# A two-layer backbone kernel: GpSimd's share of the splits, norms and taps goes to VectorE, and the narrow projections become three products of 130 columns

## The chip, the cores and the metric

The kernel runs on all 8 cores of one Trainium2 chip. The cores do not talk to each other: each computes its own 128 of the 1024 latent tokens, with the neighbouring tokens it needs computed again. The metric is the device time of the slowest core in microseconds (us). TensorE multiplies matrices, VectorE (DVE), ScalarE (ACT) and GpSimd (POOL) work elementwise, and SyncE (SP) issues the loads.

## The reference

Two layers. Layer 0 mixes tokens with a Conformer convolution, layer 1 with windowed grouped-query attention; each is followed by a gated feed-forward block (FFN) with a 3-wide convolution. All of it is float32.

```python
# layer 0
a, gt = split(h @ w_in + b_in)
z = a * sigmoid(gt)
z = depthwise_conv(z, dw_w, dw_b)          # 31 taps, along the tokens
z = silu(layer_norm(z, ln_g, ln_b))
y = z @ w_out + b_out
# layer 1
y = softmax over (window of +-128 tokens, 256 context tokens, a sink) with rotary q and k, then @ w_o
# both layers
h = h + g1 * rms_norm(y, g)
f = conv_ffn(rms_norm(h, g) * (1 + sc2) + sh2, w_up, conv_w, conv_b, w_down)   # FFN_DIM 2816
h = h + g2 * rms_norm(f, g)
```

## The kernel before

**Precision.** Channels lie on the 128 partitions in 8 tiles, tokens along the free axis. Each float32 operand is split in a high part (rounded to fp32r by ScalarE) and a low part (the rest, by a subtraction), and a product is made of three: high weight by high input, low weight by high input, high weight by low input.

**Units.** The work on TensorE is a list of units (`plan`), each one 128-column block of a weight matrix: 16 `glu`, 16 `cm` (8 blocks in two column parts), `up0`/`down0` (the FFN of layer 0), 12 `qkv`, 8 `wo`, then 22 rounds of two `up1` and one `down1` (the FFN of layer 1). The weights of a unit are loaded by SyncE into a raw slot, ScalarE writes their high part (L712), and the low part is written by GpSimd (L546) or by VectorE (L1073), as the unit's `lo` says: all of `glu`, half of `cm`, the first `up0` and parts of `down0`, `qkv` and `wo` are GpSimd's. High parts are made three units ahead (`SPLIT`), seven in the last FFN. Every engine goes through its own hand-written program in order; semaphores alone tie them.

**Wide and narrow units.** Layer 0 is computed for 644 to 676 columns, as 24 matmuls per half of the columns (`unit`, L1491). The queries, `wo` and `up1` need 130 columns only (`narrow_unit`). There, high and low input stand beside each other, so that one matmul of 260 columns has both: per tile one with the high weight (L1520) and one with the low weight (L1521), 16 in all. The two halves of the result lie beside each other in PSUM and are added by VectorE (`join_halves`, L1343) into SBUF, from where ScalarE and VectorE go on. `down1` has 16 matmuls of 256 columns in the same manner (L1782).

**The convolution of layer 0.** For each of 8 tiles k, 31 taps over 676 columns. VectorE has two chains, even and odd (L1193, opened at L1195), for most of them. `POOL_TAPS` (59 of the 248) go another way: ScalarE makes the products (L812), GpSimd adds them (L614, L617), and VectorE adds GpSimd's sum (L1200) before it adds its two chains (L1207, L1208). GpSimd also multiplies the two halves of `glu` into `zp` (L639, L640, L643), the input of the convolution.

**Joins.** Between blocks stands a join: the squares of y are summed, root and reciprocal follow (L735, L1082), y is scaled and h updated (L1123), squares of h are summed on TensorE (L1530), and the next input is scaled, shifted and split into high and low. The 8 tiles go even to VectorE, odd to GpSimd; for an odd tile ScalarE has two passes (L750 and L756), for an even tile one (L742). A join is cut into steps 0 to 4 that stand between the units of the block before or after it (`JOIN_STEPS`), so the steps and the splits of the units share the queues of VectorE and ScalarE.

Of the kernel before, what the change touches and what calls it, by code (L numbers as in the profile page):

```python
# [14 lines left out]
ALU = mybir.AluOpType  # L15
ACT = mybir.ActivationFunctionType
# [54 lines left out]
H_SUMS_AT = [3, 2, 3, 2]  # L71
Z_RING = 8
# [7 lines left out]
POOL_TAPS = [2, 7, 8, 8, 8, 8, 8, 10]  # L80

LN_EARLY = 5

WO_SPLITS_AT = 6
TAP_LIST = [(k, t) for k in range(KT) for t in range(POOL_TAPS[k])]

# [18 lines left out]
def plan():  # L105

    units = []
    for i in range(KT):
        units += [dict(name="glu", i=i, j=j, nt=KT, out="act", lo="pool") for j in range(2)]
    for part in range(2):  # L110
        units += [dict(name="cm", n=n, part=part, nt=KT, out="act", lo="pool" if part == 0 and n < SPLIT or n % 2 else "dve") for n in range(KT)]
    done = 0
    for g, fs in enumerate(GROUPS):
        upto = fs.stop + (1 if g < LAST else 0)
        for e, (f, part) in enumerate(PASSES):
            if done <= f < upto:
                units += [dict(name="up0", e=e, f=f, j=j, part=part, nt=KT, out="dve", lo="pool" if part == 0 else "dve") for j in range(2)]
        done = upto
        for part in range(2) if g == LAST else [None]:
            units += [dict(name="down0", g=g, n=n, part=part, nt=len(fs), out="act" if g == 0 else "dve",  # L120
                           lo="pool" if part == 1 and n % 2 else "dve") for n in range(KT)]
    for t in range(12):
        units.append(dict(name="qkv", t=t, nt=KT, out="narrow" if t < KT else "act", lo="pool" if t % 2 else "dve"))
    units += [dict(name="wo", n=n, nt=KT, out="narrow", lo="pool" if n % 2 else "dve") for n in range(KT)]
    for f in range(FT + 2):
        if f < FT:
            units += [dict(name="up1", f=f, j=j, nt=KT, out="narrow", lo="dve") for j in range(2)]
        if f >= 2:
            units.append(dict(name="down1", f=f - 2, nt=KT, out=None, lo="dve"))
    counts = dict(act=0, dve=0, narrow=0)  # L130
    lo_counts = dict(dve=0, pool=0)
# [4 lines left out]
    for u, x in enumerate(units):  # L136
        x["u"] = u
        at.setdefault(x["name"], u)
        lo_counts[x["lo"]] += 1
        x["lo_count"] = lo_counts[x["lo"]]  # L140
# [3 lines left out]
        if x["out"]:  # L144
# [3 lines left out]
            n_banks = 2 if x.get("part") is None and x["out"] != "narrow" else 1  # L148
# [41 lines left out]


def adds_by(q):

    return sum(1 for _, t in TAP_LIST[:q] if t)

# [22 lines left out]
def backbone(nc, xg, xh, wstream, adastream, vec, consts, bconsts, edges, rope, out):  # L218
    with ExitStack() as ctx:
# [58 lines left out]
        pool_sum = [sb(f"pool_sum{j}", [P, CONV_N], F32, rC + 2720 * (2 + j)) for j in range(2)]  # L278
# [29 lines left out]
        u1 = [[cg[i][:, 2 * P + 160 * j:2 * P + 160 * j + NQT] for i in range(2)] for j in range(2)]  # L308
# [26 lines left out]
        hi_ready, lo_dve, lo_pool = sem("hi_ready"), sem("lo_dve"), sem("lo_pool")  # L335
        unit_done, out_act, narrow_out = sem("unit_done"), sem("out_act"), sem("narrow_out")
# [43 lines left out]
        def wait_lo(eng, u):  # L380

            x = UNITS[u]
            eng.wait_ge(lo_pool if x["lo"] == "pool" else lo_dve, x["lo_count"])

        def wait_out(eng, u):

            x = UNITS[u]
            if x["out"] == "narrow":
                eng.wait_ge(narrow_out, x["out_count"])
            elif x["name"] == "up0":  # L390
                eng.wait_ge(val_tap if x["j"] else gate_tap, 2 * x["e"] + 2)
            elif x["name"] == "down0" and x["g"]:
# [4 lines left out]
        def tap_product(q):  # L397

            return (tot, inv)[q % 2][:, 0:CONV_N]

        def taps_at(u):

            k, j = u // 2 - 1, u % 2
            if k < 0:
                return range(0)
            first, n = sum(POOL_TAPS[:k]), POOL_TAPS[k]
            return range(first + n // 2 * j, first + (n if j or k == KT - 1 else n // 2))
# [129 lines left out]
        def _(pool):  # L537
            TT, TS, STT = nc.gpsimd.tensor_tensor, nc.gpsimd.tensor_scalar, nc.gpsimd.scalar_tensor_tensor

            def split(u):  # L540
                if u >= N_UNITS or UNITS[u]["lo"] != "pool":
                    return
                raw, _, _ = raw_of(u)
                nt, (hi, lo) = UNITS[u]["nt"], parts_of(u)
                pool.wait_ge(hi_ready, u + 1)
                TT(lo[:, 0:nt], raw[:, 0:nt], hi[:, 0:nt].bitcast(F32), ALU.subtract).then_inc(lo_pool, 1)  # L546

            def normalise(x, count):

                lo, hi = x["cols"]  # L550
                for k in range(1, KT, 2):
                    pool.wait_ge(inverted, count)
                    TT(x["t"][:, k, lo:hi], x["h"][:, k, lo:hi], inv[:, lo:hi], ALU.mult).then_inc(normed_pool, 1)

            def low(x, k):

                lo, hi = x["cols"]
                pool.wait_ge(in_hi, KT * input_at(x) + k + 1)
                TT(x["lo"][:, k, lo:hi], x["t"][:, k, lo:hi], x["hi"][:, k, lo:hi].bitcast(F32), ALU.subtract).then_inc(lo_odd, 1)

            def mask(x):
# [3 lines left out]
                pool.wait_ge(lo_even, done // 2)  # L565
                pool.wait_ge(lo_odd, done // 2)
# [11 lines left out]
            def join_step(x, m):  # L578

                lo, hi = x["cols"]  # L580
                if m == 0 and x is joins[1]:

                    pool.wait_ge(unit_done, AT["up0"])
                    nc.gpsimd.memset(a_both[:, 0, 0:KT:2, W_LAT:M:C0 + CTX - W_LAT].bitcast(F32), 0.0)
                    nc.gpsimd.memset(a_both[:, 1, 0:KT:2, W_LAT:M:C0 + CTX - W_LAT].bitcast(F32), 0.0)
                if m == 0:
                    for k in range(1, KT, 2):
                        pool.wait_ge(inverted, inverted_at(x, 0))
                        TT(x["y"][:, k, lo:hi], x["y"][:, k, lo:hi], inv[:, lo:hi], ALU.mult).then_inc(scaled_pool, 1)
                elif m == 2:  # L590
                    normalise(x, inverted_at(x, 1))
                elif m > 2:
                    for k in (4 * m - 11, 4 * m - 9):
                        low(x, k)
                    if m == 4 and (x["pre"][1] or x is own_join):
                        mask(x)

            def beside(x, m):
                for step in steps_of(x, m):
                    join_step(x, step)  # L600

            def taps(which):

                for q in which:
                    k, t = TAP_LIST[q]
                    if t == 0:
                        continue
                    acc = pool_sum[k % 2]
                    pool.wait_ge(act_tap, q + 1)
                    if t == 1:  # L610
                        if k >= 2:

                            pool.wait_ge(conv_done, k - 1)
                        TT(acc[:], tap_product(q - 1), tap_product(q), ALU.add).then_inc(pool_tap, 1)  # L614
                    else:
                        pool.wait_ge(pool_tap, adds_by(q))
                        TT(acc[:], acc[:], tap_product(q), ALU.add).then_inc(pool_tap, 1)  # L617
# [3 lines left out]
            normalise(first_norm, 1)  # L621
# [3 lines left out]
            pool.wait_ge(pads_set, 1)  # L625
            for u in range(SPLIT):
                split(u)
            for k in range(1, KT, 2):
                low(first_norm, k)
            for x in units_of("glu"):  # L630
                u, i = x["u"], x["i"]
                if u:
                    split(u + SPLIT - 1)
                if x["j"] == 0:
                    taps(taps_at(u))
                    continue
# [1272 lines left out]
```

## Time and profile before

| what | value |
|---|---|
| median of 2 runs | 1335.42 us (1305.09 and 1365.75) |
| profiled execution | 1305.4 us |
| its span, slowest core (6) | 1303.3 us |
| busy: PE, DVE, ACT, POOL | 1077.1, 885.3, 565.0, 364.9 us |
| mean granted TensorE clock | 0.908 of full speed |

The span runs from the first to the last instruction of the slowest core; the profiled execution's own time is 2.1 us more. The profile gives for each engine its instructions with start, duration and what ended the idle time before them. L with a number is a line of the kernel before. "x4" behind a row means that four like instructions were merged in it, and its duration is then theirs together.

### The profile page before, as it was taken

What the parts mean: (1) busy time and instruction counts of PE and PEld (TensorE: products, weight loads), DVE (VectorE), ACT (ScalarE), POOL (GpSimd) and SP (SyncE); (2) the same over time, 40 slices, a digit from 0 to 9 for tenths busy, and PEclk for the clock granted to TensorE, in tenths of its full rate; (3) what the DMA queues carried; (4) which work ended last, traced back from release to release, by engine and by line L of the source; (5) the groups of instructions that cost most, each with busy time, mean ns of one, the idle gap of its engine ahead of it and who ended that gap; (6) DMA issues with size and microseconds to landing.
All of it is one profiled execution on the core that took longest, in us unless ns stands there. A gap on an engine that the chain in (4) does not pass through costs nothing.

```text
span 1303.3 us, 18464 instructions; the slowest of 8 cores (1300.4 to 1303.3 us)
## 1 busy us (share of the span) xinstructions
PE 1077.1 (83%) x7434; PEld 1001.8 (77%) x7434; DVE 885.3 (68%) x1174; ACT 565.0 (43%) x958; POOL 364.9 (28%) x244
## 2 busy tenths in 40 slices
PE   3599995654259869999999999999975878769996
PEld 2488884542149859999999999999964866669995
DVE  0658999999987788552255524555688553479997
ACT  2533443223056656432233312333436365466673
POOL 0528996666235642000000000000353222220000
PEclk9699997776569899999999999999987989869998
DMA  9968984530004214312222222223331150348870
GB/s 290 321 203 281 285 278 131 181 114 16 0 1 146 97 51 144 114 57 89 66 81 65 70 87 71 66 80 97 114 110 49 49 179 31 114 130 254 251 240 17
DMA packets 38180, 163.57 MB, mean 126 GB/s; under 512 B 4304, under 2 KB 5584, under 8 KB 31696
## 3 DMA queue, kind: packets, MB, share of 16 engines
q1 hardware_dynamic: 38096, 162.40, 39.2%
q8 instruction: 59, 0.97, 0.3%
q14 instruction: 25, 0.20, 0.1%
HBM read 161.86 MB, written 0.52 MB: 125 GB/s over the span
## 4 chain that ended last, share of the span: by engine, by line
PE 53%; DVE 33%; ACT 5%; issue 3%; DMA 2%; POOL 2%; SPq 1%; POOLq 0%; DVEq 0%; ACTq 0%
PE PS L1491 39%; DVE odd L1193 8%; DVE even L1193 7%; PE PS L1520 3%; PE PS L1521 3%; PE PS L1782 3%; DMA ada_slot<-adastream 2%; DVE inv L1082 2%; POOL w_lo L546 1%; ACT w_hi L712 1%; DVE h L1123 1%; DVE y L1151 1%; DVE a_both L1140 1%; PE PS L1530 1%; DVE T L1131 1%
## 5 line engine op out<-in xcount | busy, mean ns | idle before, releaser
L1491 PE MATMUL PS<-a_both,w_hi 128*128 128x324 f32 (+1 forms) x1792 | 372.6, 317 | 24.3 <-POOL w_lo L546 13.9
L1491 PEld LDWEIGHTS PS<-a_both,w_hi 128*128 128x128 f32 x1792 | 299.7, 193 | 28.7 <-POOL w_lo L546 15.2
L546 POOL TENSOR_TENSOR w_lo<-raw,w_hi 128x1024 fp32r<-128x1024 f32 x48 | 134.6, 2809 | 545.3 <-ACT w_hi L712 545.2
L1491 PE MATMUL PS<-a_both,w_lo 128*128 128x324 f32 (+1 forms) x896 | 233.9, 317 | 0.0
L1073 DVE TENSOR_TENSOR w_lo<-raw,w_hi 128x1024 fp32r<-128x1024 f32 (+1 forms) x118 | 146.0, 1237 | 92.5 <-ACT w_hi L712 92.4
L712 ACT ACTIVATE w_hi<-raw 128x1024 fp32r<-128x1024 f32 (+1 forms) x166 | 171.1, 1037 | 46.8 <-PE PS L1491 46.6
L1491 PEld LDWEIGHTS PS<-a_both,w_lo 128*128 128x128 f32 x896 | 160.0, 192 | 0.3
L1193 DVE SCALAR_TENSOR_TENSOR odd<-zp,vec_sb,odd 128x676 f32<-128x676 f32 x83 | 129.7, 1562 | 0.0
L1193 DVE SCALAR_TENSOR_TENSOR even<-zp,vec_sb,even 128x676 f32<-128x676 f32 x90 | 120.6, 1340 | 0.0
L1491 PE MATMUL PS<-z_hi,w_hi 128*128 128x322 f32 x352 | 93.2, 317 | 6.1 <-POOL w_lo L546 4.5
L1491 PE MATMUL PS<-z_hi,w_lo 128*128 128x322 f32 x352 | 92.3, 315 | 0.0
L1491 PE MATMUL PS<-z_lo,w_hi 128*128 128x322 f32 x352 | 87.3, 314 | 0.4 <-DVE z_lo L1295 0.4
L1491 PE MATMUL PS<-g_hi,w_hi 128*128 128x338 f32 x256 | 65.5, 339 | 8.6 <-ACT g_hi L742 8.6
L1491 PEld LDWEIGHTS PS<-z_hi,w_hi 128*128 128x128 f32 x352 | 63.3, 193 | 6.8 <-POOL w_lo L546 4.8
L1565 PEld LDWEIGHTS PS<-vec_sb,ada_row 128*128 128x128 f32 x192 | 29.2, 215 | 50.9 <-issue 48.0
L1520 PE MATMUL PS<-n_both,w_hi 128*128 128x260 f32 x216 | 57.6, 301 | 12.4 <-POOL n_both L575 8.9
L812 ACT ACTIVATE inv<-zp,vec_sb 128x676 f32<-128x676 f32 x29 | 25.4, 876 | 97.2 <-POOL pool_sum L614 60.8
L1283 DVE SCALAR_TENSOR_TENSOR cg<-PS,vec_sb,cg 128x644 f32<-128x644 f32 (+1 forms) x26 | 20.4, 783 | 67.6 <-ACT cg L901 66.2
L1491 PEld LDWEIGHTS PS<-z_hi,w_lo 128*128 128x128 f32 x352 | 63.3, 193 | 0.2
L1491 PE MATMUL PS<-g_hi,w_lo 128*128 128x338 f32 x256 | 63.2, 330 | 0.0
L1491 PEld LDWEIGHTS PS<-z_lo,w_hi 128*128 128x128 f32 x352 | 61.7, 192 | 0.7 <-DVE z_lo L1295 0.7
L1491 PE MATMUL PS<-g_lo,w_hi 128*128 128x338 f32 x256 | 59.6, 325 | 2.9 <-DVE g_lo L1140 2.9
(257 smaller groups left out, 2145.8 us busy)
## 6 DMA issues: line engine op xcount, KB each, us to landing
raw<-wstream SPq DMA_DIRECT2D x186, 512.0 KB, 4.1
ada_slot<-adastream SPq DMA_DIRECT2D x43, 1024.0 KB, 8.0
raw<-wstream SPq DMA_DIRECT2D x16, 448.0 KB, 3.2
ada_early<-adastream SPq DMA_DIRECT2D x5, 1024.0 KB, 22.4
xin<-xg SPq DMA_DIRECT2D x1, 2704.0 KB, 13.7
h<-xh SPq DMA_DIRECT2D x1, 2584.0 KB, 36.4
out<-y SPq DMA_DIRECT2D x4, 128.0 KB, 1.9
vec_sb<-vec SPq DMA_DIRECT2D x1, 421.5 KB, 3.7
```

The costliest lines, as they stand in the source:

```text
L546: TT(lo[:, 0:nt], raw[:, 0:nt], hi[:, 0:nt].bitcast(F32), ALU.subtract).then_inc(lo_pool, 1)
L712: A(parts_of(u)[0][:, 0:nt], raw[:, 0:nt], ACT.Copy).then_inc(hi_ready, 1)
L812: A(tap_product(q), zp[:, k, 1 + t:1 + t + CONV_N], ACT.Identity, scale=col("dw_w", k * CW + t), bias=col("dw_b", k) if t == 0 else 0.0).t ...
L1073: TT(lo[:, 0:nt], raw[:, 0:nt], hi[:, 0:nt].bitcast(F32), ALU.subtract).then_inc(lo_dve, 1)
L1082: last = nc.vector.reciprocal(inv[:, lo:hi], tot[:, lo:hi])
L1193: STT(acc[:], src, tap, acc[:], ALU.mult, ALU.add).then_inc(done, 1)
L1283: STT(dst, PS[:, b:b + parts, 0:HALF], col("cw0", tap), dst, ALU.mult, ALU.add).then_inc(done, 1)
L1491: last = MM(PS[:, b + i, 0:n], w[:, k, :], mv(k)[:, c:c + n], start=start, stop=stop)
L1520: MM(to, w_high[:, k, :], both(k), start=(k == 0), stop=False)
L1521: last = MM(to, w_low[:, k, :], both(k), start=False, stop=(k == KT - 1))
L1565: last = MM(ada_sums(l, f, f + 1), ada_row[:, g % 2, r * P:(r + 1) * P], vec_sb[:, VEC["pick"][0]:VEC["pick"][0] + 2], start=True, stop=True)
L1782: last = MM(last_sums(n), w[:, n, :], z1_both[:, f], start=(f == 0 and part == 0 and n % 2 == 0), stop=(f == FT - 1 and part == 1), skip_g ...
```

## The change

- Every low part of a weight is made by VectorE; the semaphores `lo_dve` and `lo_pool` become one, `lo_ready`.
- Every norm, scaling and low part of the inputs is made by VectorE for all 8 tiles; ScalarE has one pass per tile (`high`) instead of two for the odd ones.
- The convolution has all 31 taps on VectorE's two chains; ScalarE's products, GpSimd's sums and the addition of its sum are gone. Between the taps VectorE makes two splits (after 3 and 7 pairs of taps) and the next `zp` (after 11).
- GpSimd keeps the edge masks, pads and the scaling of the probabilities.
- Narrow units go through `unit` with 130 columns: 24 matmuls instead of 16. ScalarE copies the result of queries and `wo` out of PSUM; for `up1` both engines read PSUM directly. `down1` multiplies the low weight by the high input only (128 columns).

```diff
@@ plan
-        units += [dict(name="glu", i=i, j=j, nt=KT, out="act", lo="pool") for j in range(2)]
+        units += [dict(name="glu", i=i, j=j, nt=KT, out="act") for j in range(2)]
-            units += [dict(name="up1", f=f, j=j, nt=KT, out="narrow", lo="dve") for j in range(2)]
+            units += [dict(name="up1", f=f, j=j, nt=KT, out="dve", thin=True) for j in range(2)]
...
@@ scalar
-    def shift_even(x, k):
-        act.wait_ge(normed_dve, 4 * (1 + x["s"]) + k // 2 + 1)
+    def high(x, k):
+        act.wait_ge(normed, KT * (1 + x["s"]) + k + 1)
         layer, at_m = x["pre"]
         for lo, hi, cnd in x["segs"]:
             last = A(x["hi"][:, k, lo:hi], x["t"][:, k, lo:hi], ACT.Identity, bias=mod[layer][:, cnd, at_m + k:at_m + k + 1])
         last.then_inc(in_hi, 1)
-    def modulate_odd(x, k): ...
-    def high_odd(x, k): ...
...
@@ vector
             def split(u):
-                if u >= N_UNITS or UNITS[u]["lo"] != "dve":
+                if u >= N_UNITS:
                     return
...
                 if m == 0:
                     invert(rooted_at(x, 0), x["segs"])
                     dve.wait_ge(inverted, inverted_at(x, 0))
-                    for k in range(0, KT, 2):
-                        TT(x["y"][:, k, lo:hi], x["y"][:, k, lo:hi], inv[:, lo:hi], ALU.mult).then_inc(scaled_dve, 1)
-                    for k in range(KT):
-                        update(x, k)
+                    for k in range(KT + 1):
+                        if k < KT:
+                            TT(x["y"][:, k, lo:hi], x["y"][:, k, lo:hi], inv[:, lo:hi], ALU.mult).then_inc(scaled, 1)
+                        if k:
+                            update(x, k - 1)
...
+            for u in range(SPLIT):
+                split(u)
+            for k in range(KT + 2):
+                if k < KT:
+                    scaled_input(first_norm, k)
+                if k > 1:
+                    low(first_norm, k - 2)
+            def z_product(i):
+                wait_out(dve, 2 * i + 1)
+                TT(zp[:, i, 0:G_LAT], lin[i % 2][:, 0:G_LAT], gate[i % 2][:, 0:G_LAT], ALU.mult)
+                TT(zp[:, i, ZP_C:ZP_C + CTX], lin[i % 2][:, G_LAT:G], gate[i % 2][:, G_LAT:G], ALU.mult).then_inc(z_mul, 1)
+                dve.wait_ge(z_mul, i + 1)
+                ends = ...
+                TT(ends, ends, z_edge, ALU.mult).then_inc(z_ready, 1)
+            def between_taps(k, i):
+                if i in SPLITS_BETWEEN:
+                    u = 2 * k + SPLIT + 2 + SPLITS_BETWEEN.index(i)
+                    if u < AT["cm"] + SPLIT:
+                        split(u)
+                elif i == PRODUCT_BETWEEN and k + 1 < KT:
+                    z_product(k + 1)
+            split(SPLIT)
+            split(SPLIT + 1)
+            dve.wait_ge(pads_set, 1)
+            z_product(0)
...
-                chains = (("even", even, range(begin, CW, 2), dw_even), ("odd", odd, range(begin + 1, CW, 2), dw_odd))
+                chains = (("even", even, range(0, CW, 2), dw_even), ("odd", odd, range(1, CW, 2), dw_odd))
                 dve.wait_ge(z_ready, k + 1)
                 for i in range(len(chains[0][2])):
+                    between_taps(k, i)
...
-                TT(odd[:], odd[:], pool_sum[k % 2][:], ALU.add).then_inc(dw_odd, 1)
...
@@ tensor
-                narrow_unit(x, lambda k: a_both[:, :, k, Q0:Q0 + NQT], prepared(5) if t == 0 else ())
+                unit(x, lambda k: a_hi[:, k], lambda k: a_lo[:, k], [(Q0, NQT)], prepared(5) if t == 0 else None)
...
-                    narrow_unit(x, lambda k: n_both[:, k])
+                    unit(x, lambda k: n_hi[:, k], lambda k: n_lo[:, k], [(0, NQT)])
...
-                for part, w in enumerate((w_high, w_low)):
-                    for n in range(KT):
-                        last = MM(last_sums(n), w[:, n, :], z1_both[:, f], start=(f == 0 and part == 0 and n % 2 == 0),
-                                  stop=(f == FT - 1 and part == 1), skip_group_check=True)
+                for n in range(KT):
+                    MM(last_sums(n), w_high[:, n, :], z1_both[:, f], start=(f == 0 and n % 2 == 0), stop=False, skip_group_check=True)
+                    last = MM(last_sums(n)[:, 0], w_low[:, n, :], z1_hi[:, f], start=False, stop=(f == FT - 1), skip_group_check=True)
```

## Rows read from the trace of the kernel before

**Rows 1.** The page: shares of the chain that ended last, by engine.
```profile
PE 53%; DVE 33%; ACT 5%; issue 3%; DMA 2%; POOL 2%; SPq 1%; POOLq 0%; DVEq 0%; ACTq 0%
```
**Rows 2.** Stretches: window, its length, busy us of PE, PEld, DVE, ACT, POOL; clock, DMA.
```profile
84.00:364.00 280.00, 192.22 (x1453) 158.08 (x1452) 272.82 (x217) 89.49 (x132) 182.96 (x87) 0.81 0.51 163
...
530.00:930.00 400.00, 396.99 (x2631) 396.04 (x2630) 179.79 (x198) 127.78 (x157) 3.33 (x2) 1.00 0.26 80
930.00:1050.00 120.00, 90.19 (x535) 83.91 (x535) 93.92 (x160) 57.40 (x118) 44.34 (x35) 0.90 0.20 65
...
1154.00:1280.00 126.00, 124.65 (x1004) 123.17 (x1005) 115.18 (x219) 84.75 (x140) 0.24 (x1) 0.98 0.67 212
```
**Rows 3.** One line (L1193): count, duration in ns as min/median/max, first and last start.
```profile
L1193 DVE SCALAR_TENSOR_TENSOR odd<-zp,vec_sb,odd x83: 907/914/3060, 85.5 to 360.5; 128x676 f32<-128x676 f32 x83
```
**Rows 4.** Groups by shape: busy us, mean ns of one | idle before, in us.
```profile
L546 POOL TENSOR_TENSOR w_lo<-raw,w_hi 128x1024 fp32r<-128x1024 f32 x48 | 134.6, 2809 | 545.3 <-ACT w_hi L712 545.2
L1193 DVE SCALAR_TENSOR_TENSOR odd<-zp,vec_sb,odd 128x676 f32<-128x676 f32 x83 | 129.7, 1562 | 0.0
L1073 DVE TENSOR_TENSOR w_lo<-raw,w_hi 128x1024 fp32r<-128x1024 f32 x102 | 128.5, 1260 | 65.9 <-ACT w_hi L712 65.7
```
**Rows 5.** Timeline of VectorE in the convolution: start us, us.
```profile
84.23 0.57 DVE L1195 TENSOR_SCALAR odd<-zp,vec_sb 128x676 f32<-128x676 f32 x1
...
351.34 0.91 DVE L1193 SCALAR_TENSOR_TENSOR even<-zp,vec_sb,even 128x676 f32<-128x676 f32 x1
...
361.34 0.91 DVE L1193 SCALAR_TENSOR_TENSOR even<-zp,vec_sb,even 128x676 f32<-128x676 f32 x1
...
363.55 0.42 DVE L1208 TENSOR_TENSOR T<-even,odd 128x256 f32<-128x256 f32 x1
```
**Rows 6.** Timeline of ScalarE: the high parts of weights 4, 5 and 6.
```profile
85.38 1.05 ACT L712 ACTIVATE w_hi<-raw 128x1024 fp32r<-128x1024 f32 x1
...
96.78 1.05 ACT L712 ACTIVATE w_hi<-raw 128x1024 fp32r<-128x1024 f32 x1
...
108.80 1.05 ACT L712 ACTIVATE w_hi<-raw 128x1024 fp32r<-128x1024 f32 x1
```
**Rows 7.** Timeline of VectorE ahead of the first unit.
```profile
50.30 9.41 DVE L1131 SCALAR_TENSOR_TENSOR xin<-xin,mod,inv 128x420 f32<-128x420 f32 x8
```
**Rows 8.** Timeline of TensorE: three units that waited, idle time in brackets.
```profile
487.16 0.64 PE L1491 MATMUL PS<-a_both,w_hi 128*128 128x324 f32 x1 [8.10 <-POOL w_lo L546]
...
958.94 0.64 PE L1491 MATMUL PS<-z_hi,w_hi 128*128 128x322 f32 x1 [4.51 <-POOL w_lo L546]
...
1127.07 0.39 PE L1520 MATMUL PS<-n_both,w_hi 128*128 128x260 f32 x1 [1.41 <-POOL w_lo L546]
```
**Rows 9.** Timeline of VectorE: the updates of h in two joins.
```profile
461.01 7.43 DVE L1123 SCALAR_TENSOR_TENSOR h<-y,mod,h 128x64 f32<-128x64 f32 x16
...
934.97 4.31 DVE L1123 SCALAR_TENSOR_TENSOR h<-y,mod,h 128x323 f32<-128x323 f32 x8
```
**Rows 10.** Timeline of TensorE in the last FFN: down1, then the two up1.
```profile
1274.67 1.19 PE L1782 MATMUL PS<-z_both,more_hi 128*128 128x256 f32 x8
...
1276.66 0.28 PE L1520 MATMUL PS<-n_both,more_hi 128*128 128x260 f32 x1
...
1278.58 0.28 PE L1520 MATMUL PS<-n_both,more_hi 128*128 128x260 f32 x1
```
**Rows 11.** Timeline of TensorE in the scores and the transposes.
```profile
1053.30 0.23 PE L1692 MATMUL PS<-ks,qs_hi 128*128 128x128 f32 x1
1053.36 0.33 PE L1690 MATMUL PS<-ks,qs_lo 128*128 128x256 f32 x1
1053.53 0.28 PE L1691 MATMUL PS<-ks,qs_lo 128*128 128x256 f32 x1
...
1062.03 0.71 PE L1719 MATMUL PS<-cst,prob 128*128 128x128 f32 x5
```
**Rows 12.** Timeline of TensorE at the end: the last but one down1.
```profile
1286.46 2.05 PE L1782 MATMUL PS<-z_both,w_hi 128*128 128x256 f32 x8 [3.55 <-DVE z_both L1295]
```

More of the change, by code:

```diff
@@ L108, in plan @@
     for i in range(KT):
-        units += [dict(name="glu", i=i, j=j, nt=KT, out="act", lo="pool") for j in range(2)]
+        units += [dict(name="glu", i=i, j=j, nt=KT, out="act") for j in range(2)]
     for part in range(2):
-        units += [dict(name="cm", n=n, part=part, nt=KT, out="act", lo="pool" if part == 0 and n < SPLIT or n % 2 else "dve") for n in range(KT)]
+        units += [dict(name="cm", n=n, part=part, nt=KT, out="act") for n in range(KT)]
     done = 0
@@ L146, in plan @@
             x["out_count"] = counts[x["out"]]
-            n_banks = 2 if x.get("part") is None and x["out"] != "narrow" else 1
+            n_banks = 2 if x.get("part") is None and not x.get("thin") else 1
             at_bank = (at_bank + n_banks - 1) // n_banks * n_banks % 4
@@ L537, in _ @@
         def _(pool):
[L538 to L559, printed above, removed]
+            TT, TS = nc.gpsimd.tensor_tensor, nc.gpsimd.tensor_scalar
             def mask(x):
@@ L660, in _ @@
-            ln_scale(0)
-            for k in range(1, KT, 2):
-                ln_low(0, k)
-            ln_scale(1)
-            for x in UNITS[AT["cm"]:AT["wo"]]:
-                u = x["u"]
-                if u > AT["cm"]:
-                    for later in splits_at(u):
-                        split(later)
-                if x["name"] == "cm" and x["part"] == 0:
-                    if 1 <= x["n"] <= 4:
-                        ln_low(1, 2 * x["n"] - 1)
-                elif x["name"] == "cm":
-                    beside(joins[0], x["n"])
-                elif x["name"] == "up0" and x["part"] == 0:
-                    beside(joins[1], 2 * x["f"] + x["j"])
-                elif x["name"] == "down0" and x["part"] == 1:
-                    beside(joins[2], x["n"])
-                elif x["name"] == "qkv" and x["t"] < KT:
-                    beside(joins[3], x["t"])
+            mask(joins[0])
@@ L1233, in ln_scale @@
                 dve.wait_ge(inverted, 2 + part)
-                for k in range(0, KT, 2):
+                for k in range(KT):
                     if part == 0 and k == 4:
@@ L1508, in unit @@
                     last.then_inc(unit_done, 1)
-            def narrow_unit(x, both, fresh=()):
-                u, (w_high, w_low) = x["u"], parts_of(x["u"])
-                wait_lo(pe, u)
-                for before in x["before"]:
-                    wait_out(pe, before)
-                to = PS[:, x["bank"], 0:2 * NQT].rearrange("p (a b) -> p a b", a=2)
-                for k in range(KT):
-                    for wait in fresh:
-                        wait(k)
-                    MM(to, w_high[:, k, :], both(k), start=(k == 0), stop=False)
-                    last = MM(to, w_low[:, k, :], both(k), start=False, stop=(k == KT - 1))
-                last.then_inc(unit_done, 1)
             def ones_sum(tile, waits, w, bank, sem_, n=KT):
```

244 lines of the change are left out of this document (58 added, 186 removed).

## The prediction

> **What bounds the kernel now.** I read the chain of waits first [rows 1]: TensorE holds 53% of it and VectorE 33%, so two engines take turns. Busy time by stretch shows where [rows 2]. From 84 to 364 us, the convolution, VectorE is busy 272.8 of 280 and TensorE waits. From 530 to 930 TensorE is busy 397.0 of 400: nothing the change does to VectorE can be seen there. From 930 to 1050, joins and queries, neither is full. From 1154 to 1280, the last FFN, TensorE is busy 124.6 of 126, with VectorE at 115.2 just below it.
>
> In the convolution one kind of instruction makes up VectorE's time, the tap. Its shortest and its median are 907 and 914 ns, its longest 3060 [rows 3], its mean 1562 [rows 4]. The long ones stand where GpSimd works. After GpSimd has ended, 12 taps follow from 351.34 to 361.34, 0.833 us apart [rows 5]. So a tap costs 0.833 us alone and nearly twice that beside GpSimd's additions and splits; what GpSimd takes off VectorE it makes VectorE pay for. A split is 2.81 us on GpSimd and 1.26 on VectorE [rows 4], some 1.14 from start to start.
>
> **The change part by part.** I sum against the profiled execution, 1305.4 us with a span of 1303.3; the median of the two runs, 1335.42, lies midway between 1305.09 and 1365.75, and the forecast is for an execution like the first.
>
> *Ahead of the first unit.* The scaling of x took 9.41 us of VectorE for 4 of 8 tiles [rows 7], beside GpSimd. Alone a pass of this kind costs its columns plus about 0.16 us: 8 passes in 4.31 us at 323 columns [rows 9] are 0.54 each, so the two of a tile (420 and 256) are about 1.0. Eight tiles, high and low, are 16 us, behind three splits (3.4). The clock of TensorE is low there and the unit waits on the tiles either way: -2 us.
>
> *The convolution.* Per tile of channels, alone: 29 taps at 0.833 and 2 openings at about 0.5 [rows 5] are 25.1; the two final sums 0.9; two splits 2.3; the product into zp 1.1, by the columns of its three passes: 29.2 to 29.4. Its start and its first tile are slower. The split of weight 4 is now ahead of the first product on VectorE, and ScalarE has that high part only at 86.4 (before, the taps began at 83.75); they begin at 88.7. After 3 pairs of taps VectorE reaches the split of weight 5 at 93.0, ready at 97.1 at best, after 7 pairs that of weight 6 at 105.0, ready at 109.2 [rows 6] (each less one tap product ahead of it on ScalarE): 8.3 us of stalls, since those high parts come at TensorE's pace, which the change leaves. From the second tile on TensorE is ahead: two units and their ada products take 23.4 us (85.38 to 108.80 [rows 6]) against 29. Sum: 88.7 + 37.6 + 6 x 29.2 + 25.9 = 327.4, where the last sum ended at 363.9 [rows 5]: -36.5. Bounds: the two stalls twice as long, -28; none, -45.
>
> *Joins of layer 0, to the second part of the FFN.* TensorE waited 8.10 us for a split of GpSimd [rows 8], which stood behind the join. VectorE now has 8 scalings instead of 4, but alone, and the splits too. The update of h at 461 took 7.43 us beside a GpSimd split [rows 9] and is 5.1 alone. Walking both queues I find this order: 8 scalings and updates in 8.4 us (3.3 + 5.1); then ScalarE's root, high parts and SiLU, whose turns are not changed, bound the next splits, so the wait of 8.10 shrinks rather than goes. -4.5, between 0 (VectorE's added work takes all) and -12 (all such waits go).
>
> *930 to 1050.* The wait of 4.51 [rows 8] is bounded by the same ScalarE turn and loses 1.3; in the fourth join and the eight queries VectorE loses GpSimd's company, and ScalarE copies what VectorE added. The narrow products cost more there (below), but TensorE has 30 us idle in this stretch [rows 2]. -7, between 0 and -12.
>
> *530 to 930 and the attention.* Nothing, TensorE being full [rows 2]: VectorE, at 180 of 400 us, has the room for splits. If that cover went, a split is 1.14. In the attention three splits stand together in VectorE's queue instead of two: +1.
>
> *The narrow products.* A unit was 16 matmuls of 260 columns in 1.92 us, 0.120 each [rows 10]. Now it is 24 of 130. Columns alone would be 24 x 0.061, going by the matmul of 128 columns that follows another with the same left operand [rows 11]. But the next one, with another left operand, gives its successor the start only 0.17 us later (1053.36 to 1053.53) instead of 0.12: the pair of 128 and 256 columns takes 0.23, as if 0.12 + 0.11. And five transposes of 128 columns take 0.71 in all, 0.11 apart [rows 11]. I read this as a weight load of 0.109 us that a matmul of 256 columns hides and one of 130 doesn't. So a narrow unit is 24 x 0.109 = 2.62, +0.70. In the last FFN TensorE is full, hence 44 x 0.70 = 30.8; down1 has 8 of 256 and 8 of 128, 8 x (0.12 + 0.109) = 1.83 for 1.99 [rows 10], -0.15 x 20: together +27.8. VectorE's additions of halves go (two in each round), so it is no longer late at the end: the wait of 3.55 goes and with it the low clock behind it (2.05 for eight matmuls against 1.19) [rows 10, 12]: -5. Net +23. Bounds per matmul: 0.061 and, if load and stream added up, 0.169. For `wo`, 8 x 0.70 less two waits for GpSimd's splits, one of 1.41 [rows 8] and a like one: +3. The last join, with all tiles on VectorE: +0.5.
>
> The page "TensorE: Matmul & The Clock Gate" of the Trainium skill (section "Back-to-back issue gap") gives 81 ns per matmul for a stream of load and matmul pairs at 128 columns. By it the term of +23 would be about -12; it is a rival below. The trace speaks for more than 81 here, with its 0.109.
>
> Sum: -2 - 36.5 - 4.5 - 7 + 1 + 23 + 3 + 0.5 = -22.5, a span of 1280.8, a time of 1282.9: **1283 us**, 1.7% less.
>
> **The rivals.**
> *A. Short matmuls hide part of the load.* At 0.081 us a unit is 1.94, as before; the 1248 matmuls of the last FFN and `wo` are 35 us cheaper than I sum: 1248 us. Against it stands the spacing of 0.11 of the transposes, but these are plain float32 and may be bound by their own stream; for it speaks that only the pair of fp32r rows shows the load alone. The page named above states it. At 0.061 VectorE would bind first, near 1240.
> *B. VectorE is late in the convolution more often.* If every tile met the 8.3 us of stalls of the first one, the end would be 58 us later; with half the tiles, 25: 1308. TensorE being ahead from the second tile speaks against more than one or two more: 1296.
> *C. Load and stream add up.* A narrow matmul then takes up to 0.169. Gain turns to none when it takes 18 ns more than I say (22.5/1248, at 0.127), and to more than 2% slower at 0.148. At 0.155 it is 1340. Against it: the pair in rows 11 shows overlap. It is in the last FFN that it decides, as no other engine is near full there.
> *D. GpSimd is not what makes the taps long.* Then 59 more taps at 1.45 us make it over 80 us slower; the run of 12 equal taps refutes it nearly.
>
> **How the numbers follow.** My own case 0.70, A 0.11, B 0.12, C 0.05, D 0.02. My case has its own bounds, 1268 to 1298, from the terms' bounds added as if independent, so a bit under half of it (0.29) lies below 1279, which is 2% under 1305.4 (about what a measurement of this kernel can tell from no change). A adds its 0.11; B is "same" but for 0.01 that is slower. Faster 0.40, same 0.53, slower 0.07. The range 1256 to 1300 leaves out most of A, C, D and the far side of B: 2 in 10.
>
> **What would show it.** VectorE's taps at 0.83 apart throughout, the last conv sum near 327, two stalls on ScalarE's high parts in the first tile and none later. TensorE's starts in a narrow unit 0.109 apart, a unit of 2.6 us, a round of the last FFN at 7.4 us instead of 6.1, with VectorE idle in between. No wait on GpSimd but for the masks. If narrow matmuls start 0.08 apart, A holds; at over 0.127, C. If the convolution ends after 340, the first-tile stalls recur and B holds. If the joins are no shorter, the two terms of -4.5 and -7 are wrong.

## The result, and where the time went

The changed kernel takes 1452.71 us (median of 11 runs, 1444.71 to 1455.84) against 1311.65 for the kernel before; the ratio is 1.108, with a 95% interval of 1.104 to 1.111. I had forecast 1283 us and a range of 1256 to 1300, so forecast and range are both wrong. The profiled execution took 1444.99 us with a span of 1443.2, 139.9 longer than the span before. In many executions of both kernels some cores have a lower granted clock for a while and are 10 us or more longer than the others, so spans and stages of the experiments are taken from a core without that ("an untouched core").

The page of the changed kernel: first the clock of TensorE in 40 slices, then the chain of waits by engine, then three groups (busy us, mean ns of one | idle before them).

```profile
PEclk9799998856999999999999999858985555555556
...
PE 64%; DVE 27%; ACT 3%; DMA 3%; issue 2%; SPq 1%; POOL 0%; DVEq 0%; POOLq 0%; ACTq 0%
...
L1321 PE MATMUL PS<-n_both,w_hi 128*128 128x130 f32 x432 | 138.5, 415 | 11.0 <-POOL n_both L525 10.3
L1321 PEld LDWEIGHTS PS<-n_both,w_hi 128*128 128x128 f32 x432 | 119.5, 333 | 11.3 <-POOL n_both L525 10.5
...
L1321 PE MATMUL PS<-a_both,w_hi 128*128 128x324 f32 (+2 forms) x1920 | 409.7, 322 | 22.4 <-DVE w_lo L892 9.3
```

The chain has moved from 53% to 64% on TensorE ([rows 1] has before). The last ten slices of the clock, from `wo` to the end of the last FFN, stand at 5 or 6 tenths. And the short matmuls (130 columns) last longer in the mean than those of a group of mostly 324 columns, 415 ns against 322, and their weight loads take 333 ns.

The changed kernel by stretch (window, its length, busy us of PE, PEld, DVE, ACT, POOL; clock, DMA share, GB/s), to be laid beside [rows 2]:

```profile
84.00:330.00 246.00, 183.46 (x1432) 156.07 (x1431) 235.27 (x307) 43.65 (x72) 0.00 (x0) 0.87 0.59 185
530.00:853.00 323.00, 323.00 (x2152) 322.80 (x2150) 139.29 (x147) 97.82 (x117) 0.00 (x0) 1.00 0.25 74
886.00:1011.00 125.00, 111.61 (x615) 105.57 (x614) 89.25 (x195) 56.82 (x121) 0.98 (x2) 0.80 0.22 67
1073.00:1115.00 42.00, 41.20 (x192) 41.03 (x192) 11.53 (x21) 13.27 (x33) 0.00 (x0) 0.50 0.29 87
1133.00:1431.00 298.00, 297.93 (x1402) 297.93 (x1403) 108.72 (x191) 92.14 (x150) 0.01 (x1) 0.50 0.29 90
```

The last row is most of the loss. In the last FFN TensorE is busy 297.9 of 298 us, VectorE only 108.7 and ScalarE 92.1: no engine keeps TensorE waiting, and still it runs 1402 matmuls in 298 us, 0.213 us each, at a granted clock of 0.50, which is the lower of its two levels, 1.2 GHz. Before, the same stage had 126 us at 0.98 [rows 2] and 0.120 us for a matmul of 260 columns [rows 10]. `wo` (1073 to 1115) is the same picture. TensorE's timeline (start us, us) shows how the last FFN begins and that the starts of its matmuls stay 0.21 apart:

```profile
1133.07 0.47 PE L1321 MATMUL PS<-n_both,w_hi 128*128 128x130 f32 x1 [10.31 <-POOL n_both L525]
1133.34 0.41 PE L1321 MATMUL PS<-n_both,w_lo 128*128 128x130 f32 x1
...
1199.69 0.41 PE L1321 MATMUL PS<-n_both,w_hi 128*128 128x130 f32 x1
1199.90 0.41 PE L1321 MATMUL PS<-n_both,w_lo 128*128 128x130 f32 x1
1200.12 0.41 PE L1321 MATMUL PS<-n_both,w_hi 128*128 128x130 f32 x1
```

By stage, in us, read off TensorE's timelines of both kernels (the starts and ends of the stages), beside what the prediction had. The last column is the kernel e1_pairs of the next section, which has the whole change but for the narrow products.

| stage | predicted | changed kernel | e1_pairs |
|---|---|---|---|
| start and convolution (last sum ends at 363.96 before, 329.54 after) | -38.5 | -34.4 | -36.1 |
| joins, to the second part of layer 0's FFN | -4.5 | -6.4 | -5.4 |
| second part, joins, queries, keys, values | -7 | +1.4 | -4.8 |
| attention | +1 | -0.1 | -0.3 |
| `wo` | +3 | +19.7 | -0.5 |
| join after it | +0.5 | -1.4 | +2.2 |
| last FFN (137.6 before, 298.8 after) | +23 | +161.2 | -0.1 |
| end | 0 | -0.1 | 0 |
| sum | -22.5 | +139.9 | -45.0 |

Three rows of eight carry the miss, and all three are the stages with narrow products. The clock of TensorE around `wo`, in the changed kernel and then in the kernel before, in windows as above:

```profile
1062.00:1068.00 6.00, 5.59 (x45) 3.53 (x41) 0.70 (x4) 3.85 (x12) 0.93 (x2) 1.00 0.00 0
1068.00:1074.00 6.00, 4.77 (x99) 4.62 (x100) 1.23 (x6) 1.03 (x6) 0.00 (x0) 0.77 0.01 3
1074.00:1081.00 7.00, 7.00 (x35) 7.00 (x34) 1.79 (x7) 3.57 (x9) 0.00 (x0) 0.50 0.00 0
```

```profile
1113.00:1119.00 6.00, 5.72 (x26) 5.75 (x27) 2.00 (x9) 3.97 (x11) 0.07 (x1) 0.50 0.01 3
1119.00:1134.00 15.00, 12.52 (x102) 12.10 (x101) 9.09 (x14) 6.56 (x12) 7.07 (x3) 1.00 0.47 147
```

In both kernels the clock has fallen by the time `wo` starts, after attention's last products of probabilities and values, 96 matmuls of 4 columns in some 4 us. Before, it came back after 6 us of matmuls of 260 columns. In the changed kernel the matmuls of 130 columns follow without a gap, and it doesn't come back. The last FFN begins in the same way in both, at 0.50 after a wait of 8.9 us before and 10.3 in the changed kernel. Before, where it starts at 1154.29, the clock is back within 8 us:

```profile
1156.00:1159.00 3.00, 3.00 (x15) 3.00 (x15) 0.43 (x1) 0.31 (x1) 0.00 (x0) 0.50 0.42 157
1162.00:1165.00 3.00, 3.00 (x27) 3.00 (x27) 2.69 (x6) 1.78 (x4) 0.00 (x0) 1.00 0.00 0
```

### The profile page after: what moved, and what is told of

Same layout as the page of the kernel before. It is cut to its first block, busy times and chain, and to the rows that moved or that the text cites. A ratio compares the mean times of both kernels' runs of the same rounds, so it can differ in the third digit from the quotient of the medians.

```text
span 1443.2 us, 19242 instructions; the slowest of 8 cores (1436.6 to 1443.2 us)
## 1 busy us (share of the span) xinstructions
PE 1275.5 (88%) x7914; PEld 1208.4 (84%) x7914; DVE 830.0 (58%) x1347; ACT 512.8 (36%) x891; POOL 21.0 (1%) x35
## 4 chain that ended last, share of the span: by engine, by line
PE 64%; DVE 27%; ACT 3%; DMA 3%; issue 2%; SPq 1%; POOL 0%; DVEq 0%; POOLq 0%; ACTq 0%
PE PS L1321 55%; DVE even L1040 7%; DVE odd L1040 6%; PE PS L1598 4%; DMA ada_slot<-adastream 3%; DVE w_lo L892 2%; DVE inv L901 1%; PE PS L1599 1%; DVE T L947 1%; ACT w_hi L558 1%; DVE a_both L956 1%; DVE h L939 1%; DVE y L973 1%; PE PS L1346 1%; PE PS L1373 1%
## 5 line engine op out<-in xcount | busy, mean ns | idle before, releaser
L1321 PE MATMUL PS<-a_both,w_hi 128*128 128x324 f32 (+2 forms) x1920 | 409.7, 322 | 22.4 <-DVE w_lo L892 9.3
L892 DVE TENSOR_TENSOR w_lo<-raw,w_hi 128x1024 fp32r<-128x1024 f32 (+1 forms) x166 | 199.9, 1209 | 146.6 <-ACT w_hi L558 146.3
L1321 PE MATMUL PS<-a_both,w_lo 128*128 128x324 f32 (+2 forms) x960 | 258.2, 321 | 0.0
L1321 PE MATMUL PS<-n_both,w_hi 128*128 128x130 f32 x432 | 138.5, 415 | 11.0 <-POOL n_both L525 10.3
L1321 PEld LDWEIGHTS PS<-n_both,w_hi 128*128 128x128 f32 x432 | 119.5, 333 | 11.3 <-POOL n_both L525 10.5
L1321 PE MATMUL PS<-n_both,more_hi 128*128 128x130 f32 x400 | 128.7, 415 | 0.0
L1321 PEld LDWEIGHTS PS<-n_both,more_hi 128*128 128x128 f32 x400 | 111.0, 333 | 0.0
L1321 PE MATMUL PS<-n_both,w_lo 128*128 128x130 f32 x216 | 89.6, 415 | 0.0
L1321 PE MATMUL PS<-n_both,more_lo 128*128 128x130 f32 x200 | 83.0, 415 | 0.0
L1321 PEld LDWEIGHTS PS<-n_both,w_lo 128*128 128x128 f32 x216 | 71.9, 333 | 0.0
## 6 DMA issues: line engine op xcount, KB each, us to landing
ada_early<-adastream SPq DMA_DIRECT2D x5, 1024.0 KB, 22.5
```

Source lines behind the costliest of these rows:

```text
L1321: last = MM(PS[:, b + i, 0:n], w[:, k, :], mv(k)[:, c:c + n], start=start, stop=stop)
```

## The experiments

The theory (L in the texts below, where the other letters are rival theories, and D is not the prediction's D): a matmul of 130 columns is shorter than its weight load, so the load paces the stream, 0.109 us at the high level and 0.213 at the low one; and such a stream leaves TensorE at the low level. Rivals: VectorE's added work is what costs (S), load and stream add up (C, from the prediction), a pace fixed by fresh weights (N).

**e1_pairs: the narrow units and down1 as before, the rest of the change kept.**

```
-   MM(to[:, 0], w_high, hi(k)); MM(to[:, 0], w_low, hi(k)); MM(to[:, 0], w_high, lo(k))
+   MM(to, w_high, both(k)); MM(to, w_low, both(k))      # 260 columns each
+   reduce_sum of the two halves on VectorE               # in up1, wo and queries
-   down1: w_high x 256 columns, w_low x 128
+   down1: w_high x 256 columns, w_low x 256
```

> The changed kernel with its narrow units and down1 as they were before: two products of 260 columns for each k, joined by VectorE, 16 matmuls of 256 columns in down1. Theory L (a stream of 130-column matmuls is paced by its weight loads and leaves TensorE at its low clock, 0.213 us each, so the whole loss is in the narrow products): the last FFN takes about 137 us again instead of 299, wo 21 instead of 41, the queries some 8 less; span 1443.2 - 161 - 20 - 8 = about 1254, a ratio to before of 0.96. Theory S (the loss comes from the splits and norms that VectorE now does alone, in the last FFN too): the last FFN stays over 200 us and the time over 1340. Whether VectorE, which was just below TensorE in the last FFN before, now keeps up there is open: at most +8.

Measured: 1273.9 us, a ratio of 0.974 (0.971 to 0.977) to before. So the change without its narrow products gains 2.6%, and S is out. An untouched core has a span of 1258.3, 45 less than before, where 1254 was expected. Two windows of it, `wo` and the last FFN:

```profile
1066.00:1088.00 22.00, 18.61 (x128) 17.80 (x128) 12.04 (x25) 10.67 (x22) 0.00 (x0) 0.87 0.35 119
1109.00:1247.00 138.00, 132.50 (x1056) 129.88 (x1056) 122.23 (x237) 89.58 (x150) 0.29 (x2) 0.97 0.63 194
```

The last FFN is back at 138 us and a clock of 0.97, `wo` at 22 us and 0.87. VectorE is busy 122.2 of it, TensorE 132.5.

**e2_mixed: 16 matmuls in a narrow unit, half of them short.**

```
-   MM(to, w_low, both(k))
+   MM(to[:, 0], w_low, hi(k))                            # 130 columns; down1 as changed
```

> As e1_pairs, but in each narrow unit the low weights multiply the high input alone: 8 matmuls of 260 columns and 8 of 130, down1 as in the changed kernel (256 and 128). Mean 195 columns. Theory L, if the clock stays at 1.00: a unit takes 8 x (0.12 + 0.109) = 1.83 us, a round of the last FFN 5.5 us if TensorE sets it, so 122 to 137 us for the FFN (VectorE may bind from 126 on); span 1240 to 1256. Theory L, if this mean width too leaves it at 0.50: 8 x (0.22 + 0.213) = 3.46 a unit, round 10.4, FFN about 230, span near 1355. Theory C (load and stream add up at full clock, 0.169 for the short one): 2.31 a unit, round 6.9, FFN 152, span near 1270 at a clock of 1.00.

Measured: 1275.8 us, 0.975 (0.972 to 0.978). The clock holds. TensorE's timeline of an untouched core:

```profile
1179.73 0.33 PE L1365 MATMUL PS<-n_both,w_hi 128*128 128x260 f32 x1
1179.90 0.22 PE L1367 MATMUL PS<-n_both,w_lo 128*128 128x130 f32 x1
1179.95 0.33 PE L1365 MATMUL PS<-n_both,w_hi 128*128 128x260 f32 x1
```

And a window of its last FFN:

```profile
1150.00:1200.00 50.00, 47.41 (x399) 46.46 (x397) 48.29 (x91) 35.06 (x59) 0.00 (x0) 1.00 0.84 261
```

The pair of 260 and 130 columns takes 0.22 to 0.23 us, 0.17 + 0.05 from start to start, as the pair in [rows 11]: C, with 0.12 + 0.169, is out. TensorE's rounds take 5.5 us for the 5.7 of e1_pairs at first, but 6.1 in both kernels from the eighth or so on, so the saving is not seen in the time: VectorE is busy 48.3 of 50 us there, TensorE 47.4.

**e3_extra: the changed kernel, with more columns in the same matmuls.**

```
-   MM(to[:, 0], w_high, hi(k)); MM(to[:, 0], w_low, hi(k)); MM(to[:, 0], w_high, lo(k))
+   MM(to, w_high, both(k)); MM(to, w_low, both(k)); MM(to[:, 0], w_high, lo(k))
```

> The changed kernel with more columns in the same 24 matmuls of a narrow unit: the first two products of each k take both parts of the input (260 columns, the second half goes to columns that nobody reads), the third stays at 130; 650 columns for each k instead of 390, no joins, down1 as changed. Theory L: the added columns cost nothing by themselves (a load is as long as they are) and lift the clock to 1.00: a unit 16 x 0.12 + 8 x 0.109 = 2.8 us instead of 5.12, a round of the last FFN 7.4 instead of 13.65, span near 1443 - 132 - 18 - 5 = 1288. Theory C (each matmul costs its load and its columns): the unit gets longer by 16 x 0.054 or, at the low clock, 16 x 0.108 us, the span 1480 to 1520. Theory N (nothing moves, the pace of 0.213 is fixed for fresh weights): 1443 to 1450.

Measured: 1297.1 us in one run, 156 below the changed kernel, though its narrow units stream two thirds more columns (650 for 390). On an untouched core (span 1279.9) the last FFN takes 167.0 us, where 22 rounds of the expected 7.4 are 163:

```profile
1101.68:1269.00 167.32, 166.96 (x1408) 166.82 (x1408) 109.09 (x192) 92.24 (x150) 0.00 (x0) 0.98 0.53 160
```

C expected the kernel to get slower and N no change; both are out. What is dear is the level of the clock, not the columns.

**e4_thin_only: the kernel before, with three products of 130 and nothing else.**

```
-   MM(to, w_high, both(k)); MM(to, w_low, both(k))
+   MM(to, w_high, both(k)[:, 0]); MM(to, w_low, both(k)[:, 0]); MM(to, w_high, both(k)[:, 1])
-   reduce_sum(dst, the two halves)
+   tensor_copy(dst, the one sum)
```

> The kernel before with the narrow units alone changed: three products of 130 columns for each k instead of two of 260, VectorE copying the one sum instead of adding two; GpSimd keeps its taps, splits and norms, down1 keeps 16 matmuls of 256. Theory L: the last FFN 44 x 5.12 + 22 x (2.0 to 3.5) = 270 to 300 us instead of 138, wo +20, queries +8: span 1303 + 160 to 190 = 1463 to 1493, with the clock at 0.50 in the last FFN. If the 256-column matmuls of down1 lift the clock for a part of each round, less: down to 1400. Theory S (the loss needs VectorE's new work): within 30 us of before.

Measured: 1369.6 us in one run, 63 above before. The sign is the theory's, the size isn't: I had expected 1463 to 1493, or 1400 where down1 helps. The windows of the last FFN say why:

```profile
1179.00:1210.00 31.00, 30.50 (x143) 30.50 (x144) 9.47 (x23) 9.81 (x16) 0.45 (x1) 0.50 0.29 85
1210.00:1214.00 4.00, 4.00 (x21) 4.00 (x20) 3.34 (x6) 1.44 (x2) 0.00 (x0) 0.50 0.15 20
1214.00:1216.00 2.00, 2.00 (x17) 2.00 (x16) 0.13 (x1) 1.06 (x1) 0.00 (x0) 0.80 0.79 244
1216.00:1356.00 140.00, 140.00 (x1234) 139.89 (x1233) 105.57 (x207) 79.26 (x131) 0.00 (x0) 1.00 0.58 170
```

Six narrow units run at 0.50. At 1210.28 the first down1 comes, here still 16 matmuls of 256 columns; between 1214 and 1216 the clock rises; and it stays at 1.00 for the 140 us that are left, although three quarters of the matmuls in them are the same short ones. There they start 0.11 apart:

```profile
1229.76 0.28 PE L1520 MATMUL PS<-n_both,more_hi 128*128 128x130 f32 x1
1229.87 0.27 PE L1521 MATMUL PS<-n_both,more_lo 128*128 128x130 f32 x1
1229.98 0.27 PE L1522 MATMUL PS<-n_both,more_hi 128*128 128x130 f32 x1
```

So perhaps a stream of short matmuls doesn't pull the clock down, but leaves it where it is; or each down1 holds it up. The next two kernels test that.

**e5_start: the changed kernel, with the added columns of e3_extra in the first 4 of the 44 narrow units of the last FFN.**

```
+   if x["f"] < 2:  MM(to, w_high, both(k)); MM(to, w_low, both(k)); MM(to[:, 0], w_high, lo(k))
```

> The changed kernel; only the four narrow units of the first two passes of the last FFN (f = 0 and 1) get the added columns of e3_extra (260, 260 and 130 in place of 130, 130, 130); the other 40 units and down1 are as changed. Theory K (a 130-column stream keeps the clock level that it meets: in e4_thin_only it ran at 0.213 us each until one down1 of 16 x 256 columns came, then at 0.111 to the end): the clock rises within these four units and stays at 1.00; the last FFN is 44 x 2.6 + 22 x 1.9 + 5 = about 161 us instead of 299, the span near 1305. Theory F (such a stream falls back by itself to 0.50 whatever level it meets, and e4_thin_only was held up by its down1): a few us after f = 1 it is at 0.213 each again, span 1430 or more.

Measured: 1318.0 us in one run, 135 below the changed kernel. Windows of an untouched core (span 1306.4): `wo`, which isn't edited, the first units of the last FFN, and 120 us of units as in the changed kernel:

```profile
1094.00:1112.00 18.00, 18.00 (x87) 18.00 (x86) 5.24 (x7) 5.58 (x12) 0.00 (x0) 0.50 0.32 105
...
1134.00:1141.00 7.00, 7.00 (x40) 7.00 (x40) 0.70 (x2) 2.28 (x4) 0.00 (x0) 0.60 0.28 88
1141.00:1147.00 6.00, 6.00 (x54) 6.00 (x53) 3.77 (x8) 3.69 (x7) 0.00 (x0) 1.00 0.12 30
1160.00:1280.00 120.00, 120.00 (x1070) 120.00 (x1069) 88.12 (x150) 72.79 (x117) 0.00 (x0) 1.00 0.61 192
```

`wo` is at 0.50 as before the edit; the wide units lift the clock within 7 us; 1070 matmuls follow in 120 us at 1.00, 0.112 each. Theory K (the stream keeps the level that it meets) holds and F (it falls back by itself) is out. What is shown is the stream as a whole: in each round of the last FFN 48 matmuls of 130 columns, then down1 with 8 of 256 and 8 of 128. Without any down1, `wo` shows that 192 matmuls of 130 columns stay at the low level for 42 us; no run has such a stretch, free of longer matmuls, at the high one for more than about 6 us. The last FFN takes 162 us.

**e6_down_wide: the changed kernel with down1 alone as before.**

```
-   MM(last_sums(n), w_high, z1_both[:, f]); MM(last_sums(n)[:, 0], w_low, z1_hi[:, f])
+   MM(last_sums(n), w_high, z1_both[:, f]); MM(last_sums(n), w_low, z1_both[:, f])
```

> The changed kernel with down1 alone as before (16 matmuls of 256 columns instead of 8 of 256 and 8 of 128). Each round then has 8 x 128 columns more. Theory K: it behaves as e4_thin_only did in its last FFN (176.6 us): about 35 us at 0.50, until the first down1, then 7.27 us a round at 1.00; span 1443 - 122 = about 1321. Theory D (down1 is a side matter, the narrow units alone decide): 1440 to 1450, as its matmuls of 256 columns take 0.22 instead of 0.213 at the low clock.

Measured: 1332.2 us in one run (1315.9 to 1318.0 on untouched cores, for 1321 expected). The clock rises with the first down1:

```profile
1128.00:1158.00 30.00, 29.54 (x139) 29.54 (x139) 9.16 (x19) 9.63 (x16) 0.41 (x2) 0.50 0.29 85
1158.00:1163.00 5.00, 5.00 (x30) 5.00 (x30) 2.83 (x5) 1.82 (x3) 0.00 (x0) 0.62 0.33 102
1163.00:1300.00 137.00, 137.00 (x1209) 137.00 (x1209) 96.31 (x168) 78.96 (x129) 0.00 (x0) 1.00 0.56 174
```

D is out: eight matmuls with 128 columns more in each round are worth 120 us. In the changed kernel the narrow units alone didn't decide: without the halving of eight of down1's matmuls the clock would have risen at the first down1.

**e7_first_tile: e1_pairs, and VectorE's splits in the first tile of the convolution at the times when ScalarE has their high parts.**

```
-   split(3); split(4); z_product(0)            # ahead of the first tap
+   split(3); z_product(0)
-   SPLITS_BETWEEN = (3, 7), PRODUCT_BETWEEN = 11
+   in tile 0 instead: splits at (1, 6, 14), product at 12
```

> e1_pairs with VectorE's order in the first tile of the convolution changed: the split of weight 4 is after the first product into zp and one pair of taps, that of weight 5 after 6 pairs and that of weight 6 after 14 (they were before the product, after 3 and after 7), the second product into zp after 12. The predicted stalls on ScalarE's high parts, measured at 3.8 + 4.2 us in the changed kernel, should go, and the taps begin at about 84.5 instead of 87.8: the last conv sum at 318 instead of 329.5, the time 11 us below e1_pairs, near 1263. If TensorE's products for the modulation are late by then (they were done by 278 in the changed kernel) or the stalls only move, less: 1268 to 1274.

Measured: 1268.4 us, a ratio of 0.970 (0.968 to 0.972), 5 us below e1_pairs, which ran on another chip, where 11 were expected; an untouched core has 1249.6 for 1258.3. VectorE's idle time in the convolution, by what it waited for (in all, times, longest):

```profile
DVE zp L1008 <- ACT gate L649: 6.0, 1, 6.0
DVE w_lo L893 <- ACT w_hi L563: 5.6, 3, 2.5
```

The last sum starts at 319.0 for 327.4 in e1_pairs: 8.4 of the 11 us. The taps begin at 82.6. A wait of 6.0 for the gate remains ahead of the first product, and three for high parts, 5.6 in all, where the changed kernel had 19.

**e8_pool_down: e7_first_tile, one split in each round of the last FFN given to GpSimd.**

```
+   gpsimd: for each down1: tensor_tensor(lo, raw, hi, subtract)     # and VectorE skips it
```

> e7_first_tile with GpSimd taking the low parts of down1's weights in the last FFN, one split in each round of about 5.9 us. VectorE was busy 48.3 of 50 us there and TensorE 49.6. Theory G (GpSimd's company makes VectorE's instructions longer, as the taps of the kernel before were: 1562 ns in the mean against 914): a split of 2.8 us on GpSimd takes 1.14 off VectorE and lengthens what runs beside it by 1.2 to 1.4: VectorE is the bound, the last FFN 0 to 6 us longer, 1268 to 1275; VectorE's splits that fall beside GpSimd's show over 1.6 us instead of 1.22. Rival R (narrow passes are not lengthened): VectorE falls to some 43 of 50, TensorE alone sets the round, the wait of 3.5 before the last down1 goes, 1263 or less.

Measured: 1291.7 us, on a chip where the kernel before takes 1328.5: a ratio of 0.976 (0.971 to 0.981) for e7_first_tile's 0.970. The ratio flatters it: on that chip most cores of the kernel before had a mean clock of 0.85 to 0.89 and spans of 1310 to 1327, while its untouched cores had 1298 to 1303, as on the other chips. By cores, e8_pool_down has 1282 to 1289 where untouched cores of e7_first_tile have 1250 to 1255, so it is over 30 us slower. Theory G has the sign, but is far too small, and R is out: the last FFN takes 173 us instead of 138, 7.9 us a round instead of 5.9. It takes as long on the core shown here, with a granted clock of 0.81 for most of it, as on core 5, with 0.93 to 0.98, so that clock isn't the cause. GpSimd's and VectorE's timelines in one round:

```profile
1153.94 1.22 DVE L903 TENSOR_TENSOR w_lo<-raw,w_hi 128x1024 fp32r<-128x1024 f32 x1
...
1156.19 2.39 POOL L558 TENSOR_TENSOR more_lo<-raw,more_hi 128x1024 fp32r<-128x1024 f32 x1 [5.49 <-ACT more_hi L573]
1156.24 3.41 DVE L903 TENSOR_TENSOR w_lo<-raw,w_hi 128x1024 fp32r<-128x1024 f32 x1
```

The split that VectorE starts 0.05 us after GpSimd takes 3.41 us for its usual 1.22. It lost 2.2 us while GpSimd worked for 2.39. Less the 1.1 of the split given away, that explains 1.1 of the 2.0 us that a round grew; VectorE also waits about 0.6 us a round for ScalarE, which it didn't in e7_first_tile, and the rest is not worked out. This is what "SBUF — State Buffer" of the Trainium skill says in "Who interferes with whom": a VectorE instruction with two inputs in SBUF and a GpSimd instruction that reads SBUF take one pair of ports in turn, the second blocked until the first ends. The trace agrees in size: VectorE's loss is all but GpSimd's duration, as of a stop, and GpSimd's splits take 2.39 us throughout (median).

## Why the prediction was wrong

**The convolution: right.** Its last sum ends at 329.54 for 327.4 said. (The sum counted another 2 us ahead of the first unit, which does start 1.6 us earlier, at 55.0 for 56.6; as that is part of the same stretch, the two terms together were -38.5 for -34.4.) The taps are 914 ns in the median and 921 at most over all 232, as the line's two groups show (count, min/median/max, first and last start), where [rows 3] has up to 3060:

```profile
L1040 DVE SCALAR_TENSOR_TENSOR even<-zp,vec_sb,even x120: 907/914/921, 87.8 to 327.6; 128x676 f32<-128x676 f32 x120
L1040 DVE SCALAR_TENSOR_TENSOR odd<-zp,vec_sb,odd x112: 908/914/918, 88.6 to 326.8; 128x676 f32<-128x676 f32 x112
```

The two stalls on ScalarE's high parts, in brackets in VectorE's timeline, are 8.0 us together for 8.3 said, and none of their size came later:

```profile
94.95 1.23 DVE L892 TENSOR_TENSOR w_lo<-raw,w_hi 128x1024 fp32r<-128x1024 f32 x1 [3.76 <-ACT w_hi L558]
...
107.05 1.22 DVE L892 TENSOR_TENSOR w_lo<-raw,w_hi 128x1024 fp32r<-128x1024 f32 x1 [4.21 <-ACT w_hi L558]
```

Rivals B and D are out by this.

**The joins of layer 0: right in size,** -6.4 for -4.5. What replaced the wait for a GpSimd split is a wait for VectorE's, 4.6 us at the longest. **The stretch of 930 to 1050: within its bounds, but without the narrow products alone:** -4.8 in e1_pairs for -7; in the changed kernel it is +1.4, as the queries run at 0.50 for most of their length. Attention and the join after `wo` were within 2 us.

**The narrow products: the step that failed.** The prediction took 0.109 us for a matmul that its weight load paces. As a price at full clock it was sound: 0.111 to 0.112 in e4_thin_only and e5_start, between A's 0.081 and the 0.127 from which C would have decided. (The Trainium skill, "TensorE: Matmul & The Clock Gate", section "LDWEIGHTS (loading the stationary operand)", has a load take its columns over 1.2, 107 ns for 128 as an estimate; the rows at 1.00 agree, those at 0.50 show twice that. Its 81 ns a pair, in "Back-to-back issue gap", the rule of rival A, no stream of 128 to 130 columns here reaches: the lowest is 0.111.) Had the clock stayed up, the last FFN would have taken about the 162 us of e5_start, +24 for +23 said. What I never asked is at which clock the price holds. I took the level of the kernel before (0.98, [rows 2]) as given, while it is an outcome of the very stream that the change replaces. At the low level the load takes 0.213, and as the stream doesn't lift the clock, it was 0.213 for all of it: a unit 5.12 us for 2.62, a round 13.65 for the 7.2 of e5_start (the prediction's own prices give 2 x 2.62 + 1.83 = 7.1, not the 7.4 that it lists among its signs). That is 137 us in the last FFN (against e5_start), 17 in `wo` (against the forecast) and 6 in the queries (against e1_pairs): 160 of the 162 between 1280.8 and 1443.2.

Neither bound of the term held it: 0.061 and 0.169 were both made from rows at full clock. The row that was needed was in the trace of before: `wo` begins at 0.50 and runs its first 26 matmuls there, as the window above shows, and [rows 12] has eight matmuls in 2.05 us for 1.19, which the prediction itself put down to the low clock. An end of the range at the low level, 24 x 0.213 a unit, would have put 1248 matmuls at 0.1 us more each into the "slower" side, and a rival with it.

**The rivals.** A, B, C and D all fell. C came out on the right side, but by another mechanism: at full clock the short matmuls took 0.11, not 0.15, and it was the low clock that made them dear.

**What stays open.** In 12 executions of the changed kernel, five of the 96 core spans are 1317 to 1329 us with a mean clock of 0.88 to 0.90, while the others are 1434 and more. That fits K, with a core that met the high level at the head of its last FFN or soon after, but none of these was profiled. As the slowest of eight cores counts, it helps no run.

## What to carry to other kernels

Price a change to TensorE's stream at both levels of its clock, and ask which one the new stream will find and keep: look at the granted clock at the start of each stage, not at its mean. Fewer columns can be slower: below the length of its weight load a matmul saves nothing, and here wider matmuls in the first 4 of 44 units were worth 135 us. And work on GpSimd that reads SBUF has to be priced at VectorE's stop beside it (2.2 us for a split that VectorE does in 1.2), not at VectorE's relief.

The best kernel measured is e7_first_tile: the change without its narrow products, and with its first tile reordered, at 0.970 of the time before.

## What the runs showed of the hardware

- TensorE busy 297.9 of 298 us, by the records, can sit at a granted clock of 0.50 throughout. Busy time says nothing of the level.
- The same stream, in each round 48 matmuls of 130 columns, 8 of 256 and 8 of 128, kept either level: 0.213 us each at 0.50 for 298 us, 0.112 at 1.00 for 120 us. With 8 of 128 made 256 columns in each round (e6_down_wide) it rose from the one to the other.
- A weight load that paces the stream doubles with the clock: 0.111 to 0.213 us a matmul.
- A matmul with the same left operand as the one ahead of it has its own load. In the scores of the kernel before the loads are about as far apart with the same operand (L1691 after L1690, 0.11) as with another (L1690 after L1692, 0.12):

```profile
1052.95 0.19 PEld L1690 LDWEIGHTS PS<-ks,qs_hi 128*128 128x128 f32 x1
1053.06 0.19 PEld L1691 LDWEIGHTS PS<-ks,qs_hi 128*128 128x128 f32 x1
1053.18 0.19 PEld L1692 LDWEIGHTS PS<-ks,qs_hi 128*128 128x128 f32 x1
1053.30 0.19 PEld L1690 LDWEIGHTS PS<-ks,qs_lo 128*128 128x128 f32 x1
```

  Whether such a load would cost time in a stream of short matmuls, no run shows, as matmuls of 256 columns stand between these. The 0.061 of [rows 11], the low end of my bound, I now read as a short matmul beside a longer one, as 0.17 and 0.05 in e2_mixed; no stream of short ones here has it.
- VectorE's split beside GpSimd's: 3.41 us for 1.22.
